# First matmuls in three token parts at four seams, a reordered end of the linear attention, and head splits spread over units

**Profiler page.** The page is one execution under the profiler, slowest core; times in us unless marked ns, Lnnn a source line. Parts: engine busy times, 40 slices in busy tenths (PEclk is TensorE's granted clock), DMA queues, the critical chain, the costliest instruction groups (busy, mean ns, idle before and its releaser), DMA issues.

```text
span 2500.4 us, 27614 instructions
## 1 busy us (share of the span) xinstructions
PE 2262.8 (90%) x10736; PEld 1560.5 (62%) x10736; DVE 1218.6 (49%) x1771; ACT 771.1 (31%) x1343; POOL 126.0 (5%) x154
## 2 busy tenths in 40 slices
PE   5899996988989999699788999998987888999997
PEld 5533334876843333367566888876666666788886
DVE  5411115556641111588456455558746645633455
ACT  4211113455201111453124132234315643422321
POOL 1111110000011111100000000000000000000000
PEclk9999997999879999899779999999988999999999
DMA  7899977210879996822013443322100031322320
GB/s 276 323 361 385 389 293 283 76 51 1 314 280 377 384 384 244 316 84 101 17 51 110 152 152 126 127 101 85 68 17 1 1 135 70 124 82 88 117 76 34
DMA packets 90848, 416.18 MB, mean 166 GB/s; under 512 B 16600, under 2 KB 16960, under 8 KB 51408
## 3 DMA queue, kind: packets, MB, share of 16 engines
q1 hardware_dynamic: 71024, 373.26, 38.8%
q0 software_dynamic: 19696, 41.17, 4.5%
HBM read 516.34 MB, written 31.98 MB: 219 GB/s over the span
## 4 chain that ended last, share of the span: by engine, by line
PE 77%; DVE 15%; ACT 4%; issue 2%; DMA 2%; POOL 0%; DVEq 0%; ACTq 0%; POOLq 0%
PE psum L109 15%; PE psum L110 15%; PE psum L111 15%; PE psum L878 14%; PE psum L901 7%; DVE w_low L319 2%; PE psum L868 2%; ACT w_high L295 1%; DVE rg_in L2376 1%; PE psum L2933 1%; PE psum L2924 1%; PE psum L591 1%; DVE gla_head L2376 1%; DMA rows<-in_rows 1%; PE psum L888 1%
## 5 line engine op out<-in xcount | busy, mean ns | idle before, releaser
L109 PE MATMUL psum<-x_high,w_high 128*128 128x512 f32 x848 | 346.6, 409 | 19.4 <-DVE x_low L1042 11.1
L319 DVE TENSOR_TENSOR w_low<-raw,w_high 128x2048 fp32r<-128x2048 f32 (+2 forms) x110 | 245.6, 2238 | 240.1 <-ACT w_high L295 226.7
L110 PE MATMUL psum<-x_high,w_low 128*128 128x512 f32 x848 | 338.0, 399 | 0.0
L111 PE MATMUL psum<-x_low,w_high 128*128 128x512 f32 x848 | 336.5, 397 | 0.0
L295 ACT ACTIVATE w_high<-raw 128x2048 fp32r<-128x2048 f32 (+2 forms) x110 | 204.7, 1870 | 297.3 <-PE psum L111 275.2
L109 PEld LDWEIGHTS psum<-x_high,w_high 128*128 128x128 f32 x848 | 159.6, 188 | 66.9 <-ACT u_tile L1830 8.4
L111 PE MATMUL psum<-w_low,mlp_high 128*128 128x512 f32 x512 | 201.2, 393 | 0.0
L110 PE MATMUL psum<-w_high,mlp_low 128*128 128x512 f32 x512 | 200.8, 392 | 0.0
L109 PE MATMUL psum<-w_high,mlp_high 128*128 128x512 f32 x512 | 199.6, 390 | 1.3 <-DVE mlp_low L1042 1.3
L110 PEld LDWEIGHTS psum<-x_high,w_low 128*128 128x128 f32 x848 | 159.6, 188 | 43.7 <-issue 6.4
L111 PEld LDWEIGHTS psum<-x_low,w_high 128*128 128x128 f32 x848 | 159.5, 188 | 38.8 <-issue 1.0
(11 more groups left out here) (548 smaller groups left out, 3924.8 us busy)
## 6 DMA issues: line engine op xcount, KB each, us to landing
raw_in_x<-in_moe SPq DMA_DIRECT2D x72, 1024.0 KB
raw<-in_moe SPq DMA_DIRECT2D x72, 1024.0 KB
raw<-in_mlp SPq DMA_DIRECT2D x64, 1024.0 KB
raw_in_high<-in_moe SPq DMA_DIRECT2D x54, 1024.0 KB
raw_in_low<-in_moe SPq DMA_DIRECT2D x54, 1024.0 KB
raw<-in_ada SPq DMA_DIRECT2D x48, 1024.0 KB
raw_extra<-in_moe SPq DMA_DIRECT2D x36, 1024.0 KB
raw<-in_evin SPq DMA_DIRECT2D x10, 1024.0 KB
```

What stands on the lines that cost most here:

```text
L109: pe.matmul(out, ah, bh, start=first, stop=False)
L110: pe.matmul(out, al, bh, start=False, stop=False)
L111: return pe.matmul(out, ah, bl, start=False, stop=last)
L319: dve.tensor_tensor(wl[:, 0:w], k.RAW[k.RAW_AT[c]][:, 0:w], wh[:, 0:w].bitcast(F32), ALU.subtract).then_inc(*k.V.step("low", c))
```

**Timings so far.**

| what | before |
|---|---|
| median of the runs | 2510.24 us |
| the profiled execution's own time | 2502.69 us |
| its span | 2500.4 us, 27614 instructions |
| TensorE busy (PE) | 2262.8 us (90%) |
| VectorE busy (DVE) | 1218.6 us (49%) |
| ScalarE busy (ACT) | 771.1 us (31%) |
| matmul x_high by w_high of 128x512 (L109) | 848 times, mean 409 ns |
| pitch of such matmuls, starts at 1325.96, 1326.19 and 1326.42 us | 0.23 us |
| eight transposes of 128x128 in a row (L1816) | 1.09 us |
| one reciprocal on 128x512 at the head's root (`gla_head`) | 3.36 us |
| one low part of a weight chunk (`w_low`, L319), 128x2048 | 2.3 us |

**Reference program.**

```python
def second_block(x, c, ...):
    for layer in range(2):
        shift, scale, gate = ada_mod(c, ada_w[layer, 0], ada_b[layer, 0])
        u = x * (1.0 + scale) + shift
        y = even_mixer(u, ...) if layer % 2 == 0 else fox_attention(u, ...)
        x = layer_norm(ALPHA * x + gate * y, ln_g[layer, 0], ln_b[layer, 0])
        shift, scale, gate = ada_mod(c, ada_w[layer, 1], ada_b[layer, 1])
        u = x * (1.0 + scale) + shift
        y = jnp.square(jax.nn.relu(u @ mlp_w1[layer] + mlp_b1[layer])) @ mlp_w2[layer] + mlp_b2[layer]
        x = layer_norm(ALPHA * x + gate * y, ln_g[layer, 1], ln_b[layer, 1])

# inside even_mixer, per chunk of 64 tokens and head (4 heads):
    att = jnp.where(causal, q_dec @ k_dec.T, 0.0)
    o = att @ v + q_dec @ s_prev          # s_prev: state carried from chunk to chunk
    o = rms_norm(o, gla_norm_g) * jax.nn.silu(g)   # one root per token and head
    mix = jnp.concatenate([rg_out, o], axis=-1)
    return mix @ w_out
```

**Change tried.** At each seam `first_columns` makes the first two tiles of results in three token parts (256, 128 and 128 tokens) of 256 and 128 columns; the last tile's transposes now stand after the first of these parts. VectorE makes `x_low` of tile 1 ahead of the last half residual, and a weight split is put into the seam. In the linear attention the k_end turns and state products go inside the tiles g1 and g2; outputs of a pair are interleaved; the sum of squares is a matmul with one column of ones, which leaves 128x4 numbers (a token per partition) for root and reciprocal; a diagonal of these and a matmul with ones spreads them over a row again; the norm gain and the gate are applied ahead of the root; both halves of the recurrent part's output rows stand between and after the steps of the heads. In fox, the next heads' three splits are made one per unit.

The diff, cut to its core (`outputs`, `sums`, `root_row`, `weighted` and `diagonal` are new, `first_rows_tensor` is gone):

```diff
-def unit_columns(k, pe, s, f):
-
-    if f == 0:
-        for t in range(XT):
-            pe.wait_ge(*k.after("u lo", s, t, 0))
-    elif f == DK // 2:
-        pe.wait_ge(*k.after("u lo", s, XT - 1, f))
+EARLY = 2
+
+
+def first_columns(k, pe, s, c, *labels):
+
+    wh, wl = chunk_pair(k, pe, c)
+
+    def part(i, a, b, f0=0, f1=DK):
+        for f in range(f0, f1):
+            w = slice((i * DK + f) * P, (i * DK + f + 1) * P)
+            mm = products(pe, k.PS[:, i, a:b], wh[:, w], wl[:, w], k.XH[:, f, a:b], k.XL[:, f, a:b], f == 0, f == DK - 1)
+        return mm
+
+    last = XT - 1
+    pe.wait_ge(*k.after("u lo", s, 0, 0))
+    pe.wait_ge(*k.after("u lo", s, 1, 0))
+    part(0, 0, 2 * P)
+    spread_tensor(k, pe, s, last)
+    part(1, 0, 2 * P)
+    pe.wait_ge(*k.after("u lo", s, 2, 0))
+    for i in range(EARLY):
+        part(i, 2 * P, last * P)
+    pe.wait_ge(*k.after("u lo", s, last, 0))
+    part(0, last * P, SEQ, 0, DK // 2)
+    pe.wait_ge(*k.after("u lo", s, last, DK // 2))
+    part(0, last * P, SEQ, DK // 2, DK).then_inc(*k.T.step(*labels[0]))
+    part(1, last * P, SEQ).then_inc(*k.T.step(*labels[1]))
+    k.T.mark("used", c)
...
     for t in range(XT):
-        if t >= 2:
-            split_high(k, act, k.FIRST[("even_in",)] + t - 2)
         spread_scalar(k, act, 0, t, k.UTE)
+        if t == 1:
+            split_high(k, act, k.FIRST[("even_in",)])
         if t + 2 < XT:
             root(t + 2)
+    split_high(k, act, k.FIRST[("even_in",)] + 1)
...
+    dve.wait_ge(*k.after("ada rows", 1, 3))
+    ada_pick(k, dve, 1, 2, 3, ADA_HALF)
+    ada_pick(k, dve, 1, 3, 3)
...
-    dve.wait_ge(*k.after("ada rows", 1, 3))
-    ada_pick(k, dve, 1, 2, 3, ADA_HALF)
-    ada_pick(k, dve, 1, 3, 3)
+    split_low(k, dve, k.FIRST[("even_in",)])
     unit(3)
-    split_low(k, dve, k.FIRST[("even_in",)])
     spread_vector(k, dve, 0, 2, k.UTE)
+    spread_vector(k, dve, 0, 3, k.UTE)
     split_low(k, dve, k.FIRST[("even_in",)] + 1)
-    spread_vector(k, dve, 0, 3, k.UTE)
...
         residual(t, 0)
         if t:
             scale(t - 1)
+        if t == XT - 1 and s < 3:
+            spread_vector(k, dve, s + 1, t - 2, ut)
         residual(t, 1)
         if t >= 2:
-            if s < 3:
+            if s == 3:
+                whole(t - 2)
+            elif t < XT - 1:
                 spread_vector(k, dve, s + 1, t - 2, ut)
-            else:
-                whole(t - 2)
...
-    for t in range(XT - 2, XT):
-        spread_vector(k, dve, s + 1, t, ut)
+    spread_vector(k, dve, s + 1, XT - 2, ut)
+    split_low(k, dve, k.low_next)
+    spread_vector(k, dve, s + 1, XT - 1, ut)
...
+        if t == XT - 1 and s < 3:
+            split_high(k, act, k.high_next)
         unit(t)
...
     def turn_k_end(j):
         pe.wait_ge(*k.after("k end", j))
-        pe.wait_ge(*k.after("gv out", j))
+        if j:
+            pe.wait_ge(*k.after("ev out", "l1"))
+        else:
+            pe.wait_ge(*k.after("gv out", 0))
         for t in range(XT):
-            mm = pe.transpose(k.PS[:, 4 + j, t * P:(t + 1) * P], k.GK[:, j, t * P:(t + 1) * P], const(k, "ident"))
+            mm = pe.transpose(k.PS[:, K_END_BANK[j], t * P:(t + 1) * P], k.GK[:, j, t * P:(t + 1) * P], const(k, "ident"))
         mm.then_inc(*T.step("k end turned", j))
 
-    def kv_chunks(j):
-        pe.wait_ge(*k.after("gv out", XT - 1))
-        pe.wait_ge(*k.after("k end out", 1))
-        for n in range(NCH - 1):
+    def kv_chunks(j, chunks):
+        for n in chunks:
+            if j == 0 and n == 0:
+                pe.wait_ge(*k.after("gv out", XT - 1))
+                pe.wait_ge(*k.after("k end out", 0))
             if n >= 4:
                 pe.wait_ge(*k.after("state", j, n - 4))
             elif j == 1:
+                pe.wait_ge(*k.after("k end out", 1))
                 pe.wait_ge(*k.after("state", 0, n + 4 if n < 3 else 3))
             r = slice(GCH * (n % 2), GCH * (n % 2) + GCH)
             pe.matmul(k.PS[:, 4 + n % 4, 0:2 * P], k.KET[r, j, n // 2, :],
@@ -2148,35 +2179,50 @@
         if h < 2:
             pe.wait_ge(*k.after("state", 1, 4 + h))
         else:
-            pe.wait_ge(*k.after("gla root", h - 2))
+            pe.wait_ge(*k.after("masked", h - 2))
         for t in range(XT):
             cols = slice(t * P, (t + 1) * P)
             mm = pe.matmul(k.PS[:, 4 + h % 2, cols], k.KD[r, j, cols], k.GQ[r, j, cols], start=True, stop=True)
         mm.then_inc(*T.step("gla scores", h))
 
-    def output(h):
-        j, p = divmod(h, 2)
-        r = slice(64 * p, 64 * p + 64)
-        pe.wait_ge(*k.after("masked", h))
+    def outputs(heads):
+        for h in heads:
+            pe.wait_ge(*k.after("masked", h))
+            if h >= 2:
+                pe.wait_ge(*k.after("gla o read", h - 2))
+            for t in range(XT):
+                pe.matmul(k.PS[:, 6 + h % 2, t * P:(t + 1) * P], k.GV[:, t, h * P:(h + 1) * P],
+                          k.AT[:, h % 2, t * P:(t + 1) * P], start=(t == 0), stop=False)
         pe.wait_ge(*k.after("states done"))
-        if h >= 2:
-            pe.wait_ge(*k.after("gla o read", h - 2))
-        out = k.PS[:, 6 + h % 2, :]
+        for n in range(NCH):
+            cols = slice(n * GCH, (n + 1) * GCH)
+            for h in heads:
+                j, p = divmod(h, 2)
+                r = slice(64 * p, 64 * p + 64)
+                mm = pe.matmul(k.PS[:, 6 + h % 2, cols], k.ST[r, j, n, :], k.GQ[r, j, cols], start=False, stop=n == NCH - 1)
+                if n == NCH - 1:
+                    mm.then_inc(*T.step("gla o", h))
+
+    def sums(h):
+        b = 3 if h < 2 else 4 + h % 2
+        pe.wait_ge(*k.after("gla squares", h))
+        if h < 2:
+            pe.wait_ge(*k.after("ev out", "g0"))
+        else:
+            pe.wait_ge(*k.after("gla out", h - 2))
         for t in range(XT):
-            pe.matmul(out[:, t * P:(t + 1) * P], k.GV[:, t, h * P:(h + 1) * P], k.AT[:, h % 2, t * P:(t + 1) * P],
-                      start=True, stop=False)
-            for n in (2 * t, 2 * t + 1):
-                cols = slice(n * GCH, (n + 1) * GCH)
-                mm = pe.matmul(out[:, cols], k.ST[r, j, n, :], k.GQ[r, j, cols], start=False, stop=(n % 2 == 1))
-        mm.then_inc(*T.step("gla o", h))
-
-    def sums(h):
-        pe.wait_ge(*k.after("gla squares", h))
-        pe.matmul(k.PS[:, 4 + h % 2, :], const(k, "ones"), k.GT[:, h % 2, :], start=True, stop=True).then_inc(
-            *T.step("gla sums", h))
-
-    tile("x0")
-    tile("x1")
+            mm = pe.matmul(k.PS[:, b, XT * h + t:XT * h + t + 1], k.GT[:, h % 2, t * P:(t + 1) * P], const(k, "ones")[:, 0:1],
+                           start=True, stop=True)
+        mm.then_inc(*T.step("gla sums", h))
+
+    def root_row(h):
+        pe.wait_ge(*k.after("root diagonal", h))
+        if h < 2:
+            pe.wait_ge(*k.after("masked", h + 2))
+        pe.matmul(k.PS[:, 4 + h % 2, :], const(k, "ones"), k.RD[:, h % 2, :, :].rearrange("p a b -> p (a b)"), start=True, stop=True).then_inc(
+            *T.step("root row", h))
+
+    first_columns(k, pe, 0, c + EV_CHUNK["x"], ("ev", "x0"), ("ev", "x1"))
     tile("x2")
     gates(0)
     tile("x3")
@@ -2193,35 +2239,48 @@
         tile(f"y{m}")
     gate_logits(1)
     value_rows()
-    for m in range(3):
-        tile(f"g{m}")
+    tile("g0")
     turn_k_end(0)
-    turn_k_end(1)
-    tile("g3")
-    kv_chunks(0)
-    kv_chunks(1)
+    tile("g1", lambda: (kv_chunks(0, range(4)), turn_k_end(1)))
+    kv_chunks(0, range(4, 7))
+    kv_chunks(1, (3,))
+    tile("g2", lambda: kv_chunks(1, range(3)))
+    kv_chunks(1, range(4, 7))
     scores(0)
     scores(1)
-    first_rows_tensor(k, pe)
-    for h in (0, 2):
-        if h:
-            scores(h)
-            scores(h + 1)
-        output(h)
-        output(h + 1)
-        sums(h)
-        sums(h + 1)
-
-
-def first_rows_tensor(k, pe):
-    c = k.FIRST[("even_out",)]
-    pair = chunk_pair(k, pe, c)
+    tile("g3")
+    outputs((0, 1))
+    scores(2)
+    scores(3)
+    sums(0)
+    sums(1)
+    pair = chunk_pair(k, pe, c + 11)
     pe.wait_ge(*k.after("mix lo", RGT - 1))
-    for m in range(4):
+    for m in (1, 2, 3):
         pe.wait_ge(*k.after("ev out", f"g{m}"))
     for t in range(XT):
+        if t == XT - 1:
+            pe.wait_ge(*k.after("gla root", 1))
         mm = part_rows(k, pe, 0, t, 0, t, k.XH, k.XL, pair)
-    mm.then_inc(*k.T.step("used", c))
+        if t == 0:
+            root_row(0)
+            root_row(1)
+        elif t == 1:
+            outputs((2, 3))
+        elif t == 2:
+            sums(2)
+            sums(3)
+    mm.then_inc(*T.step("used", c + 11))
+    root_row(2)
+    root_row(3)
+    pair = chunk_pair(k, pe, c + 12)
+    for t in (2, 3, 0, 1):
+        if t >= 2:
+            pe.wait_ge(*k.after("gla o read", t))
+        else:
+            pe.wait_ge(*k.after("gla out", t + 2))
+        mm = part_rows(k, pe, 1, t, 0, 4 + t, k.XH, k.XL, pair)
+    mm.then_inc(*T.step("used", c + 12))
...
```

(142 more changed lines are left out.)

**Predicted.** Two kinds of stretch, the end of the linear attention and the four seams, were taken as not bound by the number of matmuls. Savings of 36 + 10 + 7 (fox) = 53 us gave 2458 us, range 2438 to 2482.

**Outcome.** The kernel now needs 2.4% less time.

The kernel after takes 2449.12 us (median of 4 runs, 2444.43 to 2462.93), the kernel before 2508.56 us (4 runs): a ratio of 0.9763, with a 95% interval of 0.9733 to 0.9792. That is 59.4 us less, inside the range given. The profiled execution took 2453.13 us.

A forecast was written before the change was run, and what follows sets the result against it.

The forecast's parts named there:

- 36 us at the linear attention: End of the linear attention, 1183 to 1287 us: 65 to 70 us expected in place of 104, 36 us saved.
- the credit to the small root: End of the linear attention: taking the root on 128x4 numbers removes four 3.36 us reciprocals, within the 36 us saved.
- The clock taken as a follower of waits: Between the two blocks of output rows, 49 us: granted clock 0.53 because TensorE waits per pair of heads.
- The output products, taken as 8 us: End of the linear attention: outputs counted as 8 us of the about 53 us TensorE is busy.
- 10 us at the seams: Four seams: about 2 us saved at each, 3 to 4 at the first, 10 us in all.
- The pitch of small matmuls: Seams: 48 matmuls of 512 columns (11 us) become 144 small ones at some 0.11 us (16 us).
- The first seam, expected at 3 to 4 us: First of the four seams: 3 to 4 us saved, against about 2 us a seam.
- 7 us in fox: Fox attention: splits over three units remove half of the 15.5 us of waits for fox_k_low, 7 us.
- The forecast's other side: Linear attention: state products wait for later decays and small matmuls cost twice, giving 2525 us; slower had chance 0.02.

**Why the time was forecast rightly, and which terms were not.**

The main cause of the measured 59.4 us is the new order at the end of the linear attention (state products inside the tiles, output rows between the steps of the heads, output products of two heads in turn). Alone, together with the small root, it took 38.0 us off (2513.76 to 2475.81 us), and the stretch it acts on fell from 158.9 to 120.5 us. In it TensorE's idle time (the stretch less its busy time) fell from 29.0 to 11.8 us, and its busy time from 129.9 to 108.7 us with 32 more matmuls, as the mean granted clock rose from 0.80 to 0.96.

- **36 us at the linear attention.** The size was right (38.5 us between landmarks), the reason half wrong. The step that failed is the credit to the small root (root and reciprocal on 128x4 numbers in place of 128x512), "which removes four 3.36 us reciprocals". With the old wide root in the new order the kernel took 2440.41 us, ratio 0.9724 to the kernel before, and the stretch was 3.1 us shorter than with the small root. The reciprocals, four of 3.35 us, run on VectorE while TensorE has rows and other heads' products to do. The small root pays only in the old order: alone there it took 10.0 us off the stretch.
- **The clock taken as a follower of waits.** The prediction put the low clock at the heads down to waits. With the small root in the old order the two long waits for VectorE fell from 9.5 and 10.4 us to 0.8 and 2.2 us and the idle time is 12.1 us, about as little as after, but the clock stays at 0.81 and TensorE is busy 28.2 us longer. Part of it is the form of the output products. Taken head by head, a product over 128 rows and then two over 64 rows of 64 columns, they saw the clock fall from 2.4 to 1.2 GHz after TensorE had been busy for 13 us without a gap at full clock (in two traces, with 0.99 and 1.00 granted and then 0.50 and 0.51). In pairs of heads, in turn, the same products took 3.7 us a pair in the kernel after; head by head they took 10.7 us, and 14.1 us for the second pair, all of it at the lower clock. The kernel after with the head-by-head form put back had a stretch 14.2 and 19.8 us longer in two profiles, 2.8 us of the latter ahead of those products. The Trainium skill, "TensorE: Matmul & The Clock Gate", Part 1, "What's actually happening", says that the array is throttled by default and that activity releases it. The fox waits below agree, five of seven being followed by the lower clock. Here TensorE's unbroken busy row would have said full clock, and the measurement decides: 0.50 was granted inside these products. Products in turn are no cure for every case. With the linear attention's part alone, the clock fell 3 us behind the first pair taken in turn, again with TensorE busy without a gap for 13 us.
- **The output products, taken as 8 us.** They measured 3.7 us a pair, 7.4 us in all. The two heads of a pair lie on different halves of the array's rows; in turn, the 32 entries of the state products of a pair (each float32 matmul counts twice) took 2.00 us, against 0.58 us for four in the old form at full clock, 4.6 us for 32. The Trainium skill, "TensorE: Matmul & The Clock Gate", Part 3, The mechanism, says that tiles of the array on other rows overlap; the trace fits, 0.06 us an entry against 0.15 us. But it does not single this out: the score products, which take all 128 rows, also went from about 0.21 us an entry between state products to 0.12 us in a row of 16. So a part of the gain comes from not changing between the two kinds, and how large it is for the state products no run shows.
- **10 us at the seams.** Alone they took 8.7 us off (2505.33 to 2496.62 us, ratio 0.9959, interval 0.9927 to 0.999). Between landmarks of the traces before and after it is 0.5, 2.2, 0.8 and 2.2 us, 5.7 in all; over all eleven traces the stretches that begin with a seam are 8.6 to 9.4 us shorter together. So the term was about right. The pitch of small matmuls was as taken (0.12 and 0.11 us). The first seam, expected at 3 to 4 us, gave least, 0.5 us in this pair of traces and 1.5 us in the mean: TensorE did start its products early there (18.2 us after the first transposes, not 24.8), but the last `x_low` starts 26.4 us after them, before 25.8 us, so the last tile is ready no sooner.
- **7 us in fox.** Mis-sized: 15.8 us between landmarks, and 16.9 us with that part alone, against 7 forecast. In the heads' stretch not half but nearly all of the waits for the keys' low part went (11.2 to 0.3 us, the idle time in all from 18.7 to 9.7), and five of the seven had also been followed by the lower clock: 0.92 before, 0.99 after, so the same 574 matmuls were busy 89.2 and not 96.0 us. The term counted the waits only.
- **A term that was missing.** The last rows of the linear attention now wait 6.9 us for the splits of their weights. It is a new wait that the quicker stretch ran into, and it is inside the 38.5 us.

The total fell inside the range, 2438 to 2482 us, by a wide range and some luck: the largest term had the right size for a reason that was half wrong, and fox gave 9 us more than forecast. The forecast's other side (the moved state products wait for late decays) did not come: TensorE waited 0.3 us before the second pair of turns and 1.0 us, in two waits, among the state products. Those short waits are not free in every trace. In two of the six traces with the new order the lower clock was granted behind them for some 7 us, and the stretch was 2.7 us longer there.

What is left open: how much of the order's gain beyond the paired products belongs to the rows between the heads' steps and how much to the state products inside the tiles. From the second gate logits to the first scores the trace has 10.0 us less, of which 5.5 us are a tile of 24 matmuls (24 times 0.23 us) that moved behind; so about 4.5 us are left, 2.2 us of them a wait of TensorE for ScalarE's `gla_v` that is gone. Also open is what in the head-by-head products brings the clock down, and why the clock fell behind one pair taken in turn.

**What to carry to other kernels.**

Fill a wait before shortening it: once TensorE had other work there, 13.4 us of reciprocals on VectorE cost nothing, and the trick that removed them cost 3 us. A wait of 2 us that repeats can cost more than its length, because the matmuls after it may run at the lower clock (here 6.8 us of busy time beside 9.0 us of idle time in the fox heads); count the busy time of the same matmuls at both clocks. Small products on half the rows went best here in turn from two heads that lie on different halves, with the products of another shape ahead of them in one block.

**What the runs showed of the hardware.**

The granted clock can fall while TensorE is busy without a gap: 4.3 us at 0.99 and then 0.50, in products over 128 and 64 rows of float32 with 128 and 64 columns, and again in three other profiles with that form. Once it fell behind products taken in turn. Most stretches between landmarks repeat far better than whole runs: the fox heads read 98.9 to 99.0 us in six traces with the split per unit, while medians of the same kernel were 2449.1 and 2453.3 us and the part ahead of the change moved by 20 us.
